# Quadrant convolution, new first and output stages, and a reordered scan in a bidirectional mLSTM block

**Profiler page.** The page is one execution under the profiler, slowest core; times in us unless marked ns, Lnnn a source line. Parts: engine busy times, 40 slices in busy tenths (PEclk is TensorE's granted clock), DMA queues, the critical chain, the costliest instruction groups (busy, mean ns, idle before and its releaser), DMA issues.

```text
span 1799.3 us, 32651 instructions; the slowest of 8 cores (1787.1 to 1799.3 us)
## 1 busy us (share of the span) xinstructions
PE 1685.5 (94%) x9586; PEld 888.8 (49%) x9586; DVE 848.7 (47%) x2191; ACT 733.6 (41%) x1632; POOL 487.9 (27%) x675
## 2 busy tenths in 40 slices
PE   4999999999999999997896799999999999999995
PEld 3455555655555444443442355556555554444442
DVE  5337757485574222221333486685846642111134
ACT  5575555555443222222243455555554431111132
POOL 3101313021122144552323022130311221343345
PEclk9999999999999999999898899999999999999998
DMA  8931514314024556757933415142230262433456
GB/s 201 178 71 29 79 19 55 43 38 85 13 38 55 74 87 95 96 86 103 251 129 84 67 19 77 19 68 35 51 67 3 40 65 36 48 35 36 48 174 201
DMA packets 234602, 134.94 MB, mean 75 GB/s; under 512 B 159040, under 2 KB 217536, under 8 KB 234432
## 3 DMA queue, kind: packets, MB, share of 16 engines
q0 software_dynamic: 124848, 52.99, 25.4%
q1 hardware_dynamic: 109584, 79.87, 18.2%
HBM read 137.57 MB, written 23.07 MB: 89 GB/s over the span
## 4 chain that ended last, share of the span: by engine, by line
PE 85%; DVE 4%; issue 4%; DMA 3%; ACT 1%; POOL 1%; SPq 1%; DVEq 0%; POOLq 0%; ACTq 0%
PE ps_u L443 34%; PE ps_b L443 23%; PE ps_n L443 16%; PE ps_p L443 6%; PE ps_s L443 5%; DMA wv<-w_in 1%; DMA wqk<-w_in 1%; SPq L361 1%; DMA xin<-x 1%; DVE ybT L1212 1%; PE ps_n L674 1%; DVE sp L1112 0%; POOL rso L1386 0%; DVE yo L1212 0%; DVE xn L988 0%
## 5 line engine op out<-in xcount | busy, mean ns | idle before, releaser
L443 PE MATMUL ps_u<-xT,wqk 128*128 128x512 bf16 x1024 | 242.2, 382 | 25.9 <-DMA wqk<-w_in 21.9
L443 PE MATMUL ps_b<-wog,xT 128*128 128x512 bf16 x1024 | 241.9, 379 | 0.0
L1319 POOL TENSOR_SCALAR cbf<-cst,gx 128x512 bf16<-128x512 f32 x120 | 87.0, 725 | 341.5 <-DVE cst L1087 314.4
L1366 POOL TENSOR_TENSOR mgT<-tA,tB 128x512 bf16<-128x512 f32 x64 | 95.4, 1491 | 289.5 <-DVE tB L1194 289.5
L1087 DVE SCALAR_TENSOR_TENSOR cst<-cst,gx,ps_p 128x512 f32<-128x512 f32 x168 | 125.5, 747 | 88.5 <-PE ps_p L443 79.6
L443 PE MATMUL ps_u<-qkpre,diag 128*128 128x512 bf16 x640 | 159.6, 382 | 5.7 <-ACT qkt L754 4.9
L443 PEld LDWEIGHTS ps_u<-xT,wqk 128*128 128x128 bf16 x1024 | 100.4, 98 | 126.0 <-issue 29.3
L443 PEld LDWEIGHTS ps_b<-wog,xT 128*128 128x128 bf16 x1024 | 99.8, 98 | 119.0
L785 ACT CAST qkpre<-ps_u 128x512 bf16<-128x512 f32 x128 | 75.1, 586 | 151.7 <-PE ps_u L443 151.7
L754 ACT ACTIVATE tmp<-ps_n,rr 128x256 f32<-128x256 f32 x128 | 60.7, 474 | 159.2 <-DVE rr L1162 159.2
L443 PE MATMUL ps_n<-ybT,w 128*128 128x512 bf16 x512 | 120.9, 379 | 0.0
(11 more groups left out here) (237 smaller groups left out, 3046.3 us busy)
## 6 DMA issues: line engine op xcount, KB each, us to landing
xin<-x SPq DMA_DIRECT2D x32, 512.0 KB, 5.2
ybT<-x SPq DMA_DIRECT2D x32, 512.0 KB, 5.5
wqk<-w_in POOLq DMA_DIRECT2D x16, 512.0 KB, 8.6
wog<-w_in POOLq DMA_DIRECT2D x16, 512.0 KB, 8.1
w<-w_in POOLq DMA_DIRECT2D x32, 256.0 KB, 7.3
y<-yo SPq DMA_DIRECT2D x16, 512.0 KB, 3.6
y<-ybT SPq DMA_DIRECT2D x16, 512.0 KB, 3.6
wv<-w_in POOLq DMA_DIRECT2D x8, 512.0 KB, 5.6
```

The costliest lines, as they stand in the source:

```text
L443: ins = e.matmul(out, l, r, start=(i == 0), stop=(i == n - 1))
L1319: e.tensor_scalar(cbf[:, (t + 1) % 2, :, 0:256], cst32[:, m % 2, :, :], gxs(GS, 0, h, t + 1), 1.0, ALU.mult, ALU.mult).then_inc(g_cf, 1)
L1366: e.tensor_tensor(mgT[:, oc, g * 512:(g + 1) * 512], tA[:, k, :], tB[:, k, :], ALU.add).then_inc(g_mg, 1)
```

**Starting point.**

| | us |
|---|---|
| median of 3 runs | 1801.29 (1800.22 to 1804.47) |
| the profiled execution | 1800.82 |
| its span on the slowest core (7) | 1799.3 |
| the shortest span of a core | 1787.1 |
| PE busy | 1685.5 (94%) |
| PEld busy | 888.8 (49%) |
| DVE busy | 848.7 (47%) |
| ACT busy | 733.6 (41%) |
| POOL busy | 487.9 (27%) |
| PE idle for DMA wqk<-w_in, longest single wait | 21.9 |

**Reference program.**

```python
h = rms_norm(x, norm_pre_g)
proj = h @ w_in          # 9232 columns
u_a, z_a, q, k, v, o, z_b, gates, g_a, g_b = split(proj)
# branch A: centred window means (2, 4, 8, 16) minus the token, linear map per group
y_a = (mix(multiscale_pool(u_a)) * pool_scale) * silu(z_a)
# branch B
qk = silu(centred_depthwise_conv(concat(q, k), conv_qk_w, conv_qk_b))   # width 5
h_fwd = mlstm_direction(qh, kh, vh, i_pre[0], f_pre[0])
h_bwd = flip(mlstm_direction(flip(qh), flip(kh), flip(vh), ...))
hb = h_fwd + h_bwd
hb = hb * rsqrt(mean(hb * hb) + EPS) * mlstm_norm_g                      # per head
y_b = hb * sigmoid(o) * silu(z_b)
merged = sigmoid(g_a + b0) * (y_a @ w_proj_pool) + sigmoid(g_b + b1) * (y_b @ w_proj_mlstm)
return x + rms_norm(merged @ w_out, norm_post_g)
```

**Modification.**

- Convolution: `diag` holds 64x64 diagonals. A C pair (channel blocks c0 and c0+1) is 5 x 4 matmuls of 64 rows and 64 columns, one for each quadrant of the array, into two banks. The halves of q and k channels are exchanged between slots, and the bias table with them.
- Scan: 24 starts instead of 32 in a head's two passes: 16 in pass 1, the others (C pairs) in every second step of pass 2. Pass 2 forms the forward state and the next scores first, and the output gate of a step comes behind the numerators; the first scores move into pass 1.
- Beginning: weights lie in DRAM as blocks with contiguous rows for each partition, v and gate weights are one load, GpSimd builds the first diagonals, head 0's remaining units rotate over four banks.
- F2: its four results rotate over six banks. The next sequence's x tiles are transposed on TensorE there, stored to DRAM in channel order and read back with plain DMAs.
- Output stage: DVE multiplies by the gain as soon as the square has been taken, and multiplies by the root and adds x in a second instruction for a tile one step later. GpSimd's share of the addition goes.
- wqk for the second head of the second sequence is loaded during the output stage, in two separate halves.

```diff
-    for kind, ci in (("Q", 2), ("Q", 3), ("C", 2), ("Q", 0), ("C", 3), ("Q", 1), ("C", 0), ("C", 1)):
-        units += [(kind, ci, g) for g in range(NG)]
+    units = both("Q", 2, 0)
+    for g in range(1, NG):
+        units += both("Q", 2, g) + both("C", 2, g - 1)
+    units += both("Q", 0, 0) + both("C", 2, NG - 1)
...
+    starts = [k for k, u in enumerate(units) if u[0] == "Q" or u[1] % 2 == 0]
+    for i, k in enumerate(starts):
+        in_step[i if i < NT else NT + 2 * (i - NT) + 1] = (k,) if units[k][0] == "Q" else (k, k + 1)
...
-            diag = tile(st, "diag", [4, 5, 128], BF16)
+            diag = tile(st, "diag", [4, 5, 64], BF16)
...
-                    mm(out, [(diag[:, ci, j, :], qkpre[:, slot_of[ci], g * 512 + j:g * 512 + j + 512]) for j in range(5)]).then_inc(p_un, 1)
+                    for j in range(5):
+                        col = slice(g * 512 + j, g * 512 + j + 512)
+                        for oh in range(2):
+                            for ih in range(2):
+                                rows, s = slice(ih * 64, ih * 64 + 64), (oh + ih) % 2
+                                ins = e.matmul(unit_bank(H, k + ih)[oh * 64:oh * 64 + 64, :], diag[rows, ci + s, j, :], qkpre[rows, s, col],
+                                               start=(j == 0), stop=(j == 4))
+                                if j == 4 and oh == 1:
+                                    ins.then_inc(p_un, 1)
...
             def pass2(sq, h):
...
+                    if t < NT - 1:
+                        m = n_pp(H, True, t)
+                        e.wait_ge(v_ks, m + 1)
+                        e.wait_ge(v_pp, m)
+                        for dc in range(2):
+                            ins = mm(ps_p[:, dc * 256:(dc + 1) * 256], [(ksc[:, m % 2, dc * 128:(dc + 1) * 128], vtok[:, t, 0:256])])
+                        ins.then_inc(p_pp, 1)
+                        scores(H, t + 1)
...
+                    if t > 0:
+                        out_gate(sq, h, t)
                     if h + 1 < NH:
-                        unit(H + 1, NT + t)
+                        for k in in_step.get(NT + t, ()):
+                            unit(H + 1, k)
...
+                        for j in range(4):
+                            if 4 * ul + j >= 6:
+                                u0, j0 = (4 * ul + j - 6) // 4, (4 * ul + j - 6) % 4
+                                e.wait_ge(a_f2 if j0 < 2 else v_f2, 2 * (sq * 8 * NG + u0) + j0 % 2 + 1)
...
+                            if j == 1 and ul % 2 == 1 and sq + 1 < NSEQ:
+                                x1_tile(sq + 1, ul // 2)
...
-                    e.wait_ge(g_ro, n + 1)
+                    if t > 0:
+                        y_end(n - 1)
...
-                        e.scalar_tensor_tensor(yo_at(k)[:, hf * 512:(hf + 1) * 512], banks[t % R][hf], rso[:, k, :],
-                                               gpost[:, hf * 512:(hf + 1) * 512], ALU.mult, ALU.mult).then_inc(v_yo, 1)
+                        e.tensor_tensor(yo_at(k)[:, hf * 512:(hf + 1) * 512], banks[t % R][hf], gpost[:, hf * 512:(hf + 1) * 512], ALU.mult).then_inc(v_yo, 1)
...
+            def y_end(n):
+                k = n % 4
+                e.wait_ge(g_ro, n + 1)
+                e.wait_ge(xr_ld[k], 16 * (n // 4 + 1))
+                for hf in range(2):
+                    c = slice(hf * 512, (hf + 1) * 512)
+                    e.wait_ge(v_yo, 2 * n + hf + 1)
+                    e.scalar_tensor_tensor(yo_at(k)[:, c], yo_at(k)[:, c], rso[:, k, :], xre_at(k)[:, c], ALU.mult, ALU.add).then_inc(v_yr, 1)
...
-                e.dma_start(out=wv[:, :, 0:256], in_=rows(win_d, 4096 + (H % NH) * 256, 256)).then_inc(wv_ld, 16)
+                e.dma_start(out=wv[:, :, :], in_=wv_d[H % NH]).then_inc(wv_ld, 16)
...
+                    if more and t in (10, 15):
+                        load_wqk((sq + 1) * NH + 1, (10, 15).index(t))
```

More of the change, by code:

```diff
@@ L123, in place @@
         return (unit0_at if H % NH == 0 else unit_at)[u]
-    V_AT = {t: 2 + t // 2 for t in range(NT)}
-    U_AT = {2: 1, 3: 1, 4: 2, 5: 2, 6: 2, 7: 2, 8: 2, 9: 3, 10: 3, 11: 3, 12: 3, 13: 3, 14: 3, 15: 2}
-    G_AT = NT // 2 + 2
+    V_AT = {t: 3 + t // 2 for t in range(NT)}
+    U_AT = {3: 1, 4: 1, 5: 2, 6: 2, 7: 2, 8: 2, 9: 2, 10: 2, 11: 3, 12: 3, 13: 3, 14: 3, 15: 3, 16: 3}
+    G_AT = NT // 2 + 3
     slot_of = {2: 0, 3: 1, 0: 0, 1: 1}
     Q_LAST = unit_at[("Q", 1, NG - 1)] + 1
-    W_AT = (Q_LAST - NT + 1, Q_LAST - NT + 2)
+    K_LAST = unit_at[("Q", 3, NG - 1)] + 1
+    W_AT = (0, 2 * (starts.index(Q_LAST - 1) - NT) + 2)
     with contextlib.ExitStack() as es:
@@ L161, in build @@
         ybT = tile(es, "ybT", [8, S], BF16)
-        wqk = tile(es, "wqk", [8, 512], BF16)
+        wqk = tile(es, "wqk", [2, 8, 256], BF16)
         wv = tile(es, "wv", [8, 272], BF16)
@@ L252, in build @@
         wza = (wza0, wza1)
-        wua = wqk
+        wua = wqk.rearrange("p a c j -> p (a c j)").rearrange("p (c j) -> p c j", c=8)
         def u_at(hf, t):
@@ L332, in gxs, with unit_bank @@
             return gx[:, 2 * which + dr, h, i:i + 1]
+        def unit_bank(H, k):
+            return ps_unit0[k % 4] if H == 0 and k >= K0 else ps_unit[(H * NU + k) % 2]
         GK, GW, GA, GS, GC = range(5)
@@ L414, in _ @@
                 if more:
[L415 to L420, removed]
+                    e.wait_ge(xs_st, 16 * NT)
+                for i in range(2):
                     if more:
-                        x_channels(4 + t)
+                        x_back(i)
+                    load_res(sq, 2 * i)
+                    load_res(sq, 2 * i + 1)
                 if more:
-                    for t in range(8, NT):
-                        x_channels(t)
+                    x_back(2)
+                    x_back(3)
                 for t in range(NT):
@@ L434, in _ @@
                 for k in range(4):
-                    e.wait_ge(y_st[k], 16 * ((sq + 1) * NT // 4))
+                    e.wait_ge(y_st[k], 16 * ((sq + 1) * NT // 4 + (1 if not more and k == 3 else 0)))
         @block.tensor
@@ L453, in x_tile, with x1_tile @@
                 ins.then_inc(p_xt, 1)
+            def x1_tile(sq, t):
+                e.wait_ge(v_xn, sq * NT + t + 1)
+                e.wait_ge(a_x1, (sq - 1) * NT + t)
+                out = ps_nb.bitcast(BF16)
+                for c in range(8):
+                    ins = e.transpose(out[:, c * 128:(c + 1) * 128], xn1[:, c * 128:(c + 1) * 128], identb[:, :])
+                ins.then_inc(p_x1, 1)
             def v0_tile(sq, t):
@@ L475, in unit @@
                     e.wait_ge(wqk_ld, 16 * (H + 1))
-                if n >= 2:
-                    e.wait_ge(a_un, n - 1)
-                out = ps_unit[n % 2]
                 if kind == "Q":
+                    if H == 0 and k >= K0:
+                        e.wait_ge(a_un, k - 3)
+                    elif n >= 2:
+                        e.wait_ge(a_un, n - 1)
+                    out = unit_bank(H, k)
                     if H == 0:
@@ L483, in unit @@
                     elif H % NH == 0:
-                        e.wait_ge(xT_ld[g], 64 * (H // NH))
-                    mm(out, [(wqk[:, c, ci * 128:(ci + 1) * 128], xT[:, c, g * 512:(g + 1) * 512]) for c in range(8)]).then_inc(p_un, 1)
-                else:
+                        e.wait_ge(xT_ld[g], 16 * (H // NH))
+                    mm(out, [(wqk[:, ci // 2, c, ci % 2 * 128:(ci % 2 + 1) * 128], xT[:, c, g * 512:(g + 1) * 512]) for c in range(8)]).then_inc(p_un, 1)
+                elif ci % 2 == 0:
                     if k == place(H, ("C", 2, 0)):
-                        e.wait_ge(v_dg, H + 1)
+                        if H == 0:
+                            e.wait_ge(g_diag, 1)
+                        else:
+                            e.wait_ge(v_dg, H)
                         e.wait_ge(g_zero, H // NH + 1)
-                    e.wait_ge(a_un, H * NU + place(H, ("Q", ci, min(g + 1, NG - 1))) + 1)
-                    mm(out, [(diag[:, ci, j, :], qkpre[:, slot_of[ci], g * 512 + j:g * 512 + j + 512]) for j in range(5)]).then_inc(p_un, 1)
+                    e.wait_ge(a_un, k - 2 if H == 0 and k >= K0 else n)
+                    e.wait_ge(a_un, H * NU + place(H, ("Q", ci + 1, min(g + 1, NG - 1))) + 1)
+                    for j in range(5):
[7 more added lines that the diff above has]
+                                    ins.then_inc(p_un, 1)
             def gate_sums(sq):
@@ L533, in fold @@
                     e.wait_ge(fo_ld, 32)
+                    e.wait_ge(a_un, NU)
                 if i >= 1:
@@ L556, in pass1 @@
                     if h + 1 < NH:
-                        unit(H + 1, i)
+                        for k in in_step.get(i, ()):
+                            unit(H + 1, k)
                     else:
@@ L589, in scores, with out_gate @@
                 if t == 0:
-                    e.wait_ge(v_pp, n_pp(H, True, 0))
+                    e.wait_ge(v_pp, n_pp(H, True, 0) - 1)
```

(92 more changed lines are left out.)

298 lines of the change are left out of this document (168 added, 130 removed).

**Estimate beforehand.** TensorE was taken as the bound over most of the span, idling at the beginning, boundaries and end. Savings 45 + 10 + 27 + 8 + 12 - 11.4 = 90.6 us, from 1801.3 to about 1711 us, range 1678 to 1748.

**After the run.** Change in run time: -3.7%.

The kernel after takes 1736.7 us (median of 4 runs, of which three lie between 1734.3 and 1738.2) against 1801.9 us before, on the same chips: a ratio of 0.963, with a 95% interval of 0.961 to 0.965.

What follows compares the result with a forecast made beforehand.

Steps and rivals of the forecast that it cites:

- Bound by TensorE in the scans, idle at the boundaries: Whole kernel: TensorE bounds the scans, busy 158.7 of 160 us, and idles at the beginning, around the first output stage, at the end.
- The convolution's term, 45 us: Convolution matmuls: four 64x64 quadrants at once save 79.8 us, counted as 45 us after overlap, weight-load and VectorE losses.
- the forecast's strongest rival: Convolution: quadrants do not overlap, 1280 matmuls take 318.7 instead of 159.6 us, kernel about 1915 us; slower given 0.09.
- The opening, 10 us: Kernel's beginning: first value weights, first in their queue and in long packets, save 10 of the opening 20 us.
- The middle, 27 us at the second sequence's start and 8 us at the boundary before it: Around first output stage: the 21.9 us wqk wait mostly goes, with idle and clock 27 us; the boundary before gives 8.
- The end, 12 us: Last output stage: multiply no longer waits for the root, output banks come free earlier, saving 12 of 22.3 us idle.
- The transposes, 11.4 us against: Next sequence's 128 transposes, added on TensorE at 0.089 us each, cost 11.4 us on the path.
- The stage terms: All terms other than the convolution: opening 10, middle 27 and 8, end 12, less 11.4 for transposes, together 45.6 us.
- The forecast's milder miss: Forward scan: VectorE bounds it once TensorE's share falls, kernel near 1745 us; no separate chance given.

**Why the prediction was right in the time and wrong in a term.**

**The main cause of the gain.** Of the 65 us, about 48 come from the new stages around the scans and about 17 from the rebuilt scan with its quadrant convolution (median core of one trace each: 1794.1 us before, 1746.0 us with the old scan in the new stages, 1729.0 us after). The kernel that splits the gain kept the new beginning, merge, boundary and output stages and had the old scan put back (whole 128x128 convolution, old order inside a step, one unit in each of 32 steps). It took 1752.5 us, 0.973 of the time before with an interval of 0.972 to 0.975, against 0.963 for the whole change. Of the new stages only the output arithmetic was put back alone; what the beginning, the boundary and the transposes gave or cost is read from the traces. About 3.4 of the 48 us lie in the heads of the first sequence, since that kernel kept the new order of units and the new loads there.

**Bound by TensorE in the scans, idle at the boundaries: right.** In the scans before, TensorE was busy for 158.7 of 160 us. With the new stages around the old scan, the two largest gains lie where TensorE had idled: the output stage of the first sequence with pass 1 of the next head went from 197.0 to 166.1 us, the last output stage with the end from 78.4 to 63.2 us.

**The convolution's term, 45 us: mis-sized, and this is the step that failed.** The prediction took 79.8 us that halving the convolution's matmuls would save, and counted 45 us after losses at the overlap, weight loads and VectorE. The overlap is real, which refutes the forecast's strongest rival (quadrants one after another, about 1915 us): a pair, that is the convolution of two channel blocks over 512 tokens, has a pace of 1.21 us on TensorE instead of 2.15 us, so 64 pairs save 60 us. The 79.8 us came from busy time, which counts 0.249 us for a matmul where the pace is 0.215 us. What reached the end, with the step order and the uneven distribution that came with it, was about 17 us. Undoing the quadrants alone costs 35.5 us, which looks near the 45, but that measures them inside a scan that had been reshaped for them. The other 43 us went as follows. (There are eight heads, 0 to 3 and 4 to 7; a conv head is one of the six, all but 3 and 7, in which the next head's convolutions are done, 8 pairs in each. A start is a step in which TensorE does such a unit or pair.)

- 16 of the 64 pairs lie outside the scans, in the first stage and in the output stage. There TensorE waits for others as well: in the first 145 us 17.8 us for normalised tiles behind a load, and 8.6 us for ScalarE's evacuations of units. With whole matmuls put back, the first stage took 102.7 us instead of 103.3 us, and the output stage 118.6 us instead of 116.0 us. So of 15 us saved on TensorE, some 2 counted. The Trainium skill, TensorEngine Tiling (Array Packing), PSUM Bottleneck, says that tiling speeds up TensorE but not the evacuation of PSUM. The traces agree: ScalarE evacuates a pair in 1.27 us, longer than the pair's 1.21 us of TensorE.
- A pair needs both of its halves in one step, so a head has 24 starts in place of 32, and 8 steps of pass 2 have none. That alone is dear: with whole matmuls and the old order, 24 starts took 1803.8 us and 32 starts 1752.5 us. With 24 starts TensorE waited for GpSimd's cast of the forward state, 48 times and 34.9 us in all, against 1.4 us with even steps. The new order, which forms the state first and does the output gate between the numerators of one step and those of the next, removes this wait. With the old order put back alone the kernel took 1765.1 us, 28.4 us more. A conv head with quadrants and the old order takes 108.2 us, no better than the 108.3 us before: half of the rebuilt scan brings nothing without the other half.
- In the new order and with quadrants, a conv head takes 102.9 us, 3.7 us less than the 106.6 us of the old scan in the same stages, though the convolution is 7.5 us cheaper. Of the missing 3.8 us, 1.7 stand between the forward state's matmuls and the scores behind them, nearly all in one wait a head for VectorE's weighing, at the second scores matmul of pass 2 (8.7 us in all). 1.0 us stands behind scores matmuls: in 7 steps of pass 2 the numerators start 0.31 to 0.34 us after them instead of 0.11 us. Both are there with whole matmuls in the new order too, where a head takes 109.6 us. 0.7 us belongs to the quadrants: 0.09 us ahead of each of the 8 pairs, which whole matmuls in the same order do not have (the output gate's 8 matmuls ahead of a pair take 1.82 us instead of 1.72 us, the v projection's 0.965 us instead of 0.872 us). The Trainium skill, TensorEngine Tiling (Array Packing), Key Properties, says that changing the tiling mode drains TensorE. The traces agree with such a cost at the entry into the quadrants, of 0.09 us.
- Heads 0 and 4, which have no v projection in pass 1, gained 1.9 and 2.0 us (101.2 to 99.3 and 104.2 to 102.2 us). Their pass 1 got longer, 37.6 us against 33.4 us in the old scan (head 0) and 41.8 us against 35.8 us (head 4). With 24 starts it holds 12 Q units and 4 pairs in place of 10 Q and 6 C units, about 1.8 us more of TensorE's work, taken from pass 2. In head 4 it also has waits for ScalarE of 0.66 us before and 0.55 us behind every pair; in head 0, where other small products fill the steps, 0.22 us before every pair.

Against the 7.5 us of each conv head, the six heads lost 26 us (15 in heads 1, 2, 5 and 6, 11 in heads 0 and 4), and 13 us were lost outside the scans. That is 39 of the 43 us; the rest was not separated.

**The opening, 10 us: mis-sized.** 3.9 us were gained up to the first state sum. The value weights are there earlier, as forecast, but TensorE is busy for 2.7 us of the first 22, against 2.0 before, since its next wait is for the second tile of x: 17.3 us for the normalised tile, behind a load. The chain that ended last has the loads of constants (11.1 us) and of x (9.15 us) there, at 186 GB/s. No kernel was run with the old beginning alone.

**The middle, 27 us at the second sequence's start and 8 us at the boundary before it: about right, mechanism right.** The old scan in the new stages gains 30.9 us from the first output matmul to the end of the next pass 1. The wait for wqk of 21.9 us is gone, and so are the 12.3 us for the transposed x. The full change has only 22.8 us there; 6.0 of the 8.1 us between the two are head 4's longer pass 1. A wait came to light that the prediction had not seen: ScalarE goes on only when the last y tile is stored, and that store stands in SyncE's queue behind eight transposing DMAs. The order was so before, under the longer wait for wqk; with the old scan in the new stages it made TensorE wait 8.1 us, after the full change 3.8 us. The chain of the kernel after (start, us, what):

```profile
956.43 0.69 ACT qkt L824
957.15 1.34 SPq L417
...
958.58 1.48 SPq L417
...
960.15 2.34 SPq L417
...
962.58 3.03 DMA y<-ybT
...
965.79 0.60 ACT qkpre L860
```

With the store moved ahead, TensorE waited 3.5 us for k's tokens in its place; the median core was 3.2 us shorter in the trace, but the slowest core took 1733.6 and 1735.4 us, no less than some executions of the kernel after.

**The end, 12 us: near in size (15.1 us), wrong in the path.** The prediction said that the multiply no longer waits for the root and the output banks come free earlier. The banks are 3.6 us (first to last matmul 58.9 us before, 55.3 us after, which is 16 tiles of 3.45 us). The other 11.5 us are the tail behind the last matmul, 19.3 us before and 7.8 us after: root, multiply and add were a loop of VectorE and GpSimd of 4.41 us a tile, so the vector work fell behind TensorE. With the old arithmetic put back alone the kernel took 1754.7 us, 18.0 us more, with that loop again at its end.

**The transposes, 11.4 us against: over-sized.** 128 of them take 7.3 us of TensorE's pace, 0.057 us each in groups of 8. The 0.089 us of the forecast were busy time, which counts the end of each group's last matmul (241 ns for one) on top of the pace. The first merge stage, where they stand, became 6.3 us longer, from 223.1 to 229.4 us.

**Why the total came near.** The forecast was 1711 us and the measured time 1736.7 us, inside the range. The stage terms were summed to 45.6 us and measured about 48; the miss is the convolution's 45 us, of which 17 came. That the stage terms came out so close is partly luck: the opening gave 6 us less than forecast and the middle 4 us less, while the end gave 3 us more, the transposes cost 5 us less, and the heads of the first sequence gained 3.4 us for which the forecast had no term. The forecast's milder miss, a forward scan bound by VectorE near 1745 us, is near in number but is not what the trace shows: TensorE is still busy for 156.0 of 160 us of the scans, and its waits for VectorE's weighing are 8.7 us in all.

**What to carry to other kernels.**

A cheaper operation counts only in the stretches where its engine has the last word, and only if the schedule that it forces stays even: multiply the saving by the share of calls in such stretches, and then look at the steps that lose their filler. When two parts of a change serve each other, undoing each alone over-counts them (35.5 + 28.4 us here, for some 17 us together); put back the whole old arrangement as well. In a stage that ends the kernel, read the pace of each engine's loop per tile, as the slower one returns as a tail behind the last matmul.

**What the hardware showed that was not expected.**

Four 64x64 quadrant matmuls of 512 columns went through in 0.243 us (1.21 us for 20), where one whole matmul has a pace of 0.215 us: 3.5 times as fast as four whole ones one after another. The Trainium skill, TensorE: Matmul & The Clock Gate, Part 3: Packing small matmuls, gives 3.07 times for four tiles of 32 rows and a few ns for each further tile. The overlap agrees, and the factor measured here, for tiles of 64x64, is higher.

Each entry into the quadrants costs 0.09 us in the scans. The same 8 matmuls of the output gate are followed after 1.82 us by a pair of quadrants (first two lines, kernel after) and after 1.72 us by whole matmuls (last two, quadrants undone alone):

```profile
281.76 1.89 PE L474 MATMUL ps_b<-wog,xT 128*128 128x512 bf16 x8
283.58 1.27 PE L540 MATMUL ps_u<-qkpre,diag 64*64 64x512 bf16 x20
...
288.18 1.89 PE L472 MATMUL ps_b<-wog,xT 128*128 128x512 bf16 x8
289.90 2.33 PE L472 MATMUL ps_u<-qkpre,diag 128*128 128x512 bf16 x10
```

An evacuation by ScalarE costs the same for the quadrants as for whole matmuls (0.684 and 0.687 us a bank on average; 1.27 us for two in a row). After gaps in the boundary the granted clock is 0.88 in the stretch, and the same 20 matmuls take 2.35 us, which is the lower of the two levels (1.2 against 2.4 GHz), behind idle times of 4.5 and 1.6 us:

```profile
944.23 1.27 PE L540 MATMUL ps_u<-qkpre,diag 64*64 64x512 bf16 x20
950.02 2.35 PE L540 MATMUL ps_u<-qkpre,diag 64*64 64x512 bf16 x20 [4.52 <-ACT qkt L824]
953.99 2.35 PE L540 MATMUL ps_u<-qkpre,diag 64*64 64x512 bf16 x20 [1.61 <-ACT qkt L824]
```
